# The router by token tile in plain fp32, tile 1's low half behind the one-hot rows, and split gates for the slots, in a two-layer trunk with a mixture of experts

**Trace summary.** How to read it: one execution, slowest core, us unless ns; L and a number is a source line. 1 busy time by engine, 2 the same in 40 slices (tenths; PEclk the granted TensorE clock), 3 DMA queues, 4 the chain that set the end, 5 groups by cost and what they waited for, 6 DMA issues and landing times.

```text
span 818.9 us, 12438 instructions
## 1 busy us (share of the span) xinstructions
PE 747.8 (91%) x5004; PEld 601.7 (73%) x5004; DVE 403.6 (49%) x703; ACT 279.4 (34%) x480; POOL 46.1 (6%) x88
## 2 busy tenths in 40 slices
PE   4998889999898989999899888999998989899992
PEld 4987777789787966555499678878897888655551
DVE  4774975664537512111558388548444582121125
ACT  4455343435424111111334552434544231111111
POOL 3400000000004100000010000001000000000000
PEclk8999999999999999999999999999999998999996
DMA  8981224584329259999974231356641651799971
GB/s 279 349 280 52 79 69 160 186 275 140 122 65 398 57 206 364 417 415 415 323 259 141 104 104 52 103 195 216 207 158 49 253 210 51 269 396 415 416 302 54
DMA packets 62529, 176.13 MB, mean 215 GB/s; under 512 B 3856, under 2 KB 37056, under 8 KB 53248
## 3 DMA queue, kind: packets, MB, share of 16 engines
q1 hardware_dynamic: 57856, 162.80, 54.2%
q0 software_dynamic: 4032, 12.24, 4.5%
q10 hardware_dynamic: 576, 0.20, 0.1%
HBM read 174.18 MB, written 1.05 MB: 214 GB/s over the span
## 4 chain that ended last, share of the span: by engine, by line
PE 71%; DVE 15%; DVEq 4%; issue 4%; ACT 4%; DMA 1%; POOL 0%; ACTq 0%; POOLq 0%; SPq 0%
PE ring L1818 14%; PE ring L1851 7%; PE quad L1452 5%; PE quad L1454 5%; PE quad L1453 5%; PE ring L1452 5%; PE ring L1454 5%; PE ring L1453 5%; PE quad L1863 4%; DVE w_lo L889 3%; PE ring L1725 2%; PE ring L1704 2%; PE quad L1768 1%; DVE x_lo L914 1%; PE quad L1769 1%
## 5 line engine op out<-in xcount | busy, mean ns | idle before, releaser
L889 DVE TENSOR_TENSOR w_lo<-raw,w_hi 128x1024 fp32r<-128x1024 f32 (+1 forms) x116 | 132.8, 1185 | 90.6 <-ACT w_hi L619 88.0
L1452 PE MATMUL ring<-x_hi,w_hi 128*128 128x256 f32 x480 | 141.8, 295 | 15.2 <-DVE x_lo L914 5.2
L619 ACT CAST w_hi<-raw 128x1024 fp32r<-128x1024 f32 (+1 forms) x116 | 112.2, 1018 | 81.7 <-PE quad L1454 73.7
L1453 PE MATMUL ring<-x_lo,w_hi 128*128 128x256 f32 x480 | 138.5, 289 | 0.0
L1454 PE MATMUL ring<-x_hi,w_lo 128*128 128x256 f32 x480 | 138.4, 288 | 0.0
L1452 PEld LDWEIGHTS ring<-x_hi,w_hi 128*128 128x128 f32 x480 | 95.0, 198 | 20.1 <-issue 10.6
L1453 PEld LDWEIGHTS ring<-x_lo,w_hi 128*128 128x128 f32 x480 | 95.2, 198 | 0.5 <-issue 0.5
L1454 PEld LDWEIGHTS ring<-x_hi,w_lo 128*128 128x128 f32 x480 | 94.9, 198 | 0.0
L637 ACT ACTIVATE arena<-ring 128x512 f32<-128x512 f32 (+1 forms) x68 | 36.6, 567 | 78.0 <-PE ring L1454 64.2
L1818 PE MATMUL ring<-raw,x_slots 128*64 128x256 f32 x448 | 56.6, 410 | 4.4 <-ACT arena L837 4.4
L1379 DVE TENSOR_TENSOR y_lo<-ring,y_hi 128x512 fp32r<-128x512 f32 x32 | 22.1, 692 | 72.9 <-ACT y_hi L844 72.9
(11 more groups left out here) (294 smaller groups left out, 1306.8 us busy)
## 6 DMA issues: line engine op xcount, KB each, us to landing
raw<-in_moe_w_gate SPq DMA_DIRECT2D x20, 1024.0 KB, 5.9
raw<-in_moe_w_up SPq DMA_DIRECT2D x16, 1024.0 KB, 8.5
w_raw<-in_moe_w_up SPq DMA_DIRECT2D x16, 1024.0 KB, 10.7
w_raw<-in_moe_w_down SPq DMA_DIRECT2D x16, 1024.0 KB, 10.2
raw<-in_w_in SPq DMA_DIRECT2D x14, 1024.0 KB, 11.3
raw<-in_moe_w_down SPq DMA_DIRECT2D x12, 1024.0 KB, 9.6
raw<-in_xattn_wk SPq DMA_DIRECT2D x8, 1024.0 KB, 6.0
raw<-in_w_out SPq DMA_DIRECT2D x8, 1024.0 KB, 5.0
```

What stands on the lines that cost most here:

```text
L619: nc.scalar.copy(unit_slot(u, 0, n)[:, s], raw[:, SLOT[u], s]).then_inc(hi_done, 1)
L889: low = nc.vector.tensor_tensor(unit_slot(u, 1, n)[:, s], raw[:, SLOT[u], s], unit_slot(u, 0, n)[:, s].bitcast(F32), ALU.subtract)
L1452: mm(out, a_hi, b_hi, start=first, stop=False)
L1453: mm(out, a_hi, b_lo, start=False, stop=False)
```

**Timings so far.**

| what | before |
|---|---|
| median of three runs | 823.14 us |
| the profiled execution, its own time | 820.59 us |
| the profiled execution, span from first to last instruction | 818.9 us |
| TensorE busy | 747.8 us (91%) |
| VectorE busy | 403.6 us (49%) |
| ScalarE busy | 279.4 us (34%) |
| chain that ended last, by engine | PE 71%, DVE 15%, ACT 4%, DMA 1% |
| granted TensorE clock, mean of the span | 0.967 |
| granted TensorE clock, each stretch between 252.0 and 286.0 us | 1.00 |
| DMA, 307 to 389 us (slices 16 to 19 of 40) | 364 to 417 GB/s |

**Reference program.**

```python
def route_gates(xt, router_w, router_b):
    n_tok = xt.shape[0]
    scores = jax.nn.sigmoid((xt @ router_w).astype(jnp.float32))
    sel = scores + router_b.astype(jnp.float32)
    group_score = jnp.sum(lax.top_k(sel.reshape(n_tok, N_GROUPS, EXPERTS_PER_GROUP), TOP_K)[0], axis=-1)
    best_group = jnp.argmax(group_score, axis=-1)
    in_group = (jnp.arange(N_EXPERTS) // EXPERTS_PER_GROUP)[None, :] == best_group[:, None]
    _, idx = lax.top_k(jnp.where(in_group, sel, -jnp.inf), TOP_K)
    w = jnp.take_along_axis(scores, idx, axis=-1)
    w = w / jnp.sum(w, axis=-1, keepdims=True)
    return jnp.sum(jax.nn.one_hot(idx, N_EXPERTS, dtype=jnp.float32) * w[..., None], axis=1)

def grouped_moe(x, router_w, router_b, w_gate, w_up, w_down):
    ...
    for e in range(N_EXPERTS):
        h = jax.nn.silu(xt @ w_gate[e]) * (xt @ w_up[e])
        out = out + gates[:, e:e + 1] * (h @ w_down[e])
    return out.reshape(bsz, s_len, d)

def reference(...):
    ...
    for l in range(DEPTH):
        h = hybrid_mixer(x, ...)
        x = layer_norm(ALPHA * x + h, ln1_g[l], ln1_b[l])
        h = memory_cross_attention(x, mem, ...)
        x = layer_norm(ALPHA * x + h, ln2_g[l], ln2_b[l])
        h = grouped_moe(x, router_w, router_b, moe_w_gate[l], moe_w_up[l], moe_w_down[l])
        x = layer_norm(ALPHA * x + h, ln3_g[l], ln3_b[l])
    return x
```

**Modification.** The logits are computed for each tile of 128 tokens by itself, in eight plain fp32 products with the transposed rows as the stationary factor and 16 columns, so that they come out with the tokens on the rows; the copy and the turning back are gone. The transposed rows are copied once, unsplit (`xT`), three banks by ScalarE and one by VectorE. Tile 0's logits and exponential stand ahead of tile 1's transposes. On VectorE the low half of tile 0's rows stays ahead of the scores; that of tile 1 is made in two parts behind the first one-hot rows. The first gather takes the products in an order by chunk in which those that need tile 1's low half come last. The gates are halved and split into a high and a low half (`half_gates`), brought to the slots by single-pass products with four columns, and added there. The router's own weights are no longer split in the prologue. The core of the diff:

```diff
@@ -96,8 +96,7 @@
     jobs += [("cpt0", "act")]
     for i in range(4):
         jobs += ([(f"cpt{i + 1}", "act")] if i < 3 else []) + [(f"cpv{i}", "act")]
-    jobs += [(f"xc{i}", "dve") for i in range(4)]
-    jobs += [("rt0", "act"), ("rt1", "act")]
+    jobs += [("xc0", "act"), ("xc1", "act"), ("rt0", "act"), ("xc2", "act"), ("xc3", "dve"), ("rt1", "act")]
     jobs += [(f"gb{i}", "act") for i in range(8)]
     return jobs
@@ -178,6 +177,7 @@
         x_hi = sb("x_hi", [P, DC, SEQ], F32R)
         x_lo = sb("x_lo", [P, DC, SEQ], F32R)
         x_slots = nc.alloc_sbuf_tensor_at("x_slots", [P, 2, DC, SEQ], F32, offset=X_HI)
+        xT = x_slots[:, 0, :, :]
         mem_kT = sb("mem_kT", [P, T * D])
         Y_HI = -(-nc.sbuf_base // 32) * 32
         y_hi = sb("y_hi", [P, YC, SEQ], F32R)
@@ -201,8 +201,7 @@
         minus_half = sb("minus_half", [P, 4])
         order = sb("order", [P, PER_GROUP, PER_GROUP])
         pinv = sb("pinv", [P, 2, PAD + 1])
-        rw = sb("rw", [P, 3 * P], F32R)
-        rw_hi, rw_lo = (rw[:, i * P:(i + 1) * P].rearrange("p (c e) -> p c e", c=DC) for i in range(2))
+        rw = sb("rw", [P, DC, E])
         rb = sb("rb", [P, E])
         ms = sb("ms", [P, 4])
         rs = sb("rs", [P, 4])
@@ -218,6 +217,7 @@
         minus_mean = sb("minus_mean", [P, 1])
         about_mean = sb("about_mean", [P, 1])
         gates = sb("gates", [P, T, E])
+        half_gates = sb("half_gates", [P, T, PAIRS, 4], F32R)
         before = sb("before", [P, P])
         slots = sb("slots", [P, EXPERT_SLOTS])
         place = sb("place", [P, T, E])
...
@@ -696,8 +693,6 @@
                     nc.scalar.activation(rope_cos[:], ang[:, 2, :], ACT.Sin)
                     nc.scalar.activation(rope_sin[:], ang[:, 3, :], ACT.Sin)
                     act.drain().then_inc(rope_sined, 1)
-                    act.wait_ge(rw_full, 16)
-                    nc.scalar.copy(rw_hi, rwraw).then_inc(rwhi, 1)
                 move("cq", l, cT[:, 0:2, :], bank2("cq"), unit=0)
                 ahead(0)
                 ahead(1)
@@ -794,14 +789,24 @@
                 ahead(U_O + 1)
 
                 norm_stats(1, l)
-                x_high("xc", l)
-                for t in range(T):
+                def turned_x(j):
+                    t, c = j // 2, 4 * (j % 2)
+                    move(f"xc{j}", l, xT[:, c:c + 4, t * P:(t + 1) * P], bank(f"xc{j}").rearrange("p (a b) -> p a b", a=4))
+
+                def logits_exp(t):
+                    act.wait_ge(misc_ready, misc_done(f"rt{t}", l))
+                    nc.scalar.activation(rt[:, 1, t, :], bank(f"rt{t}")[:, 0:E], ACT.Exp, scale=-1.0).then_inc(act_emptied, 1)
+
+                def rows_high(t):
                     nc.scalar.copy(xn_hi[:, t], X[:, t, :].rearrange("p (q c) -> p c q", c=DC)).then_inc(xn_hi_done, 1)
-                move("rt0", l, logitsT, bank("rt0")[:, 0:SEQ])
-                act.wait_ge(misc_ready, misc_done("rt1", l))
-                nc.scalar.activation(rt[:, 1], bank("rt1")[:, 0:SEQ].rearrange("p (t e) -> p t e", t=T)[:, :, 0:E],
-                                     ACT.Exp, scale=-1.0).then_inc(act_emptied, 1)
-
+
+                turned_x(0)
+                turned_x(1)
+                rows_high(0)
+                logits_exp(0)
+                turned_x(2)
+                rows_high(1)
+                logits_exp(1)
 
                 def layer_end():
...
@@ -1258,12 +1260,16 @@
                 for i in range(2):
                     ahead(U_O + i)
                 layer_norm(1, l, unit_used, used(U_O + 3, l))
-                x_low("xc", l, 3)
-                for t in range(T):
+                dve.wait_ge(misc_ready, misc_done("xc3", l))
+                nc.vector.tensor_copy(xT[:, 4:8, P:2 * P], bank("xc3").rearrange("p (a b) -> p a b", a=4)).then_inc(dve_emptied, 1)
+
+                def rows_low(t, chunks):
                     dve.wait_ge(xn_hi_done, l * T + t + 1)
-                    last = nc.vector.tensor_tensor(xn_lo[:, t], X[:, t, :].rearrange("p (q c) -> p c q", c=DC),
-                                                   xn_hi[:, t].bitcast(F32), ALU.subtract)
-                last.then_inc(xn_lo_done, 1)
+                    nc.vector.tensor_tensor(xn_lo[:, t, chunks, :],
+                                            X[:, t, :].rearrange("p (q c) -> p c q", c=DC)[:, chunks, :],
+                                            xn_hi[:, t, chunks, :].bitcast(F32), ALU.subtract).then_inc(xn_lo_done, 1)
+
+                rows_low(0, slice(0, DC))
 
 
                 dve.wait_ge(act_emptied, emptied("rt1", l))
@@ -1318,6 +1324,13 @@
                 nc.vector.reciprocal(grp[:, 0, 10:12], grp[:, 0, 8:10])
                 dve.drain()
                 nc.vector.tensor_tensor(gates[:], weight, view(grp[:, 0, 10:12], [[1, T], [0, E]]), ALU.mult)
+                dve.drain()
+                of_pairs = gates[:].rearrange("p t (j e) -> p (t j) e", e=2)
+                halves = half_gates[:].rearrange("p t j e -> p (t j) e")
+                nc.vector.tensor_scalar(halves[:, :, 0:2], of_pairs, 0.5, None, ALU.mult)
+                dve.drain()
+                nc.vector.scalar_tensor_tensor(halves[:, :, 2:4], of_pairs, 0.5, halves[:, :, 0:2].bitcast(F32), ALU.mult,
+                                               ALU.subtract)
                 dve.drain().then_inc(gates_ready, 1)
@@ -1340,6 +1353,8 @@
                     dve.drain().then_inc(slots_ready, 1)
 
                 one_hot(0)
+                rows_low(1, slice(0, DC // 2))
+                rows_low(1, slice(DC // 2, DC))
                 nc.vector.tensor_scalar(fits[:], grp[:, 0, 12:13], float(EXPERT_SLOTS), None, ALU.is_le)
                 dve.drain().then_inc(fits_ready, 1)
                 for q in range(1, E // PER_GROUP):
@@ -1386,8 +1401,13 @@
                     dve.wait_ge(slot_gated, l + 1)
                     for e in range(2):
                         rows = of_pair(e)
-                        nc.vector.tensor_scalar(slot_gates[rows, :], ring[rows, 3, 0:E].rearrange("p (j e) -> p e j", e=2)[:, e, :],
-                                                0.5, None, ALU.mult)
+                        parts = ring[rows, 3, 0:2 * E].rearrange("p (j e) -> p e j", e=4)
+                        nc.vector.tensor_copy(slot_gates[rows, :], parts[:, e, :])
+                    dve.drain()
+                    for e in range(2):
+                        rows = of_pair(e)
+                        parts = ring[rows, 3, 0:2 * E].rearrange("p (j e) -> p e j", e=4)
+                        nc.vector.tensor_tensor(slot_gates[rows, :], parts[:, 2 + e, :], slot_gates[rows, :], ALU.add)
                     dve.drain()
                     gather_move(2)
                     hidden(0)
@@ -1493,17 +1513,17 @@
                 for _ in range(n):
                     mm(o[:, 0:P], ident[:], ident[:], start=True, stop=True)
 
-            def transpose_x(name, l, n):
-
-                for j in range(4):
+            def transpose_x(name, l, n, tiles=range(T)):
+
+                for j in (2 * t + i for t in tiles for i in range(2)):
                     t, c0 = j // 2, 4 * (j % 2)
                     if name == "mt":
                         pe.wait_ge(mem_full, l * 16 + 16)
                     elif l == 0 and n == 0:
                         pe.wait_ge(start_full, 16 * T)
                     else:
-                        if n != 1 and j % 2 == 0:
-                            keep_busy(f"{name}3", l, ((19, 6) if n else (12, 14))[t])
+                        if n == 0 and j % 2 == 0:
+                            keep_busy(f"{name}3", l, (12, 14)[t])
                         pe.wait_ge(x_ready, l * (3 * T) + (n * T + t + 1))
                     o = free(f"{name}{j}", l)
                     for c in range(4):
@@ -1728,22 +1748,27 @@
                 for i in range(4):
                     pe.wait_ge(y_ready, l * 11 + (8 + i))
                     into_quad(y_hi, y_lo, 2 * i, 2, U_O + i, l, i == 0, i == 3)
-                transpose_x("xc", l, 2)
-                keep_busy("rt0", l, 4)
+                def logits(t):
+
+                    o = free(f"rt{t}", l)
+                    for k in range(DC):
+                        r = mm(o[:, 0:E], xT[:, k, t * P:(t + 1) * P], rw[:, k, :], start=k == 0, stop=k == DC - 1)
+                    r.then_inc(misc_ready, 1)
+
+                keep_busy("xc2", l, 19)
+                transpose_x("xc", l, 2, (0,))
+                keep_busy("xc2", l, 4)
+                if l == 0:
+                    pe.wait_ge(rw_full, 16)
+                pe.wait_ge(act_emptied, emptied("xc1", l))
+                logits(0)
+                transpose_x("xc", l, 2, (1,))
+                keep_busy("rt1", l, 3)
+                pe.wait_ge(act_emptied, emptied("xc2", l))
                 pe.wait_ge(dve_emptied, emptied("xc3", l))
-
-                o = free("rt0", l)
-                for k in range(DC):
```

(64 more changed lines are left out.)

**Outcome.** The edit saved 1.7% of the run time.

The changed kernel takes 809.42 us, the median of four runs (807.4 to 810.23), against 822.47 us for the kernel before beside it. The ratio is 0.9834, with a 95% interval from 0.9807 to 0.9861: faster by 13 us. The profiled execution took 807.4 us, with a span of 805.7 us against 818.9.

A forecast was written before the change was run, and what follows sets the result against it. One serial chain was taken to set the pace where the change acts. Its terms, 2.9 - 0.6 + 2.2 = 4.5 us a layer, gave 9 us for two layers: 814 us predicted, between 809.5 and 819.5 us.

The forecast's parts named there:

- The low half ahead of the scores: VectorE, routing of each layer: with only tile 0's low half (2.1 us) ahead, the scores start 3.2 us earlier.
- The scores' start: First layer's routing, VectorE: scores start at about 263.8 us instead of 267.03.
- The logits of a tile: TensorE, ahead of the scores: eight plain fp32 products with few columns, 0.22 us each, take about 1.8 us.
- The fillers: TensorE behind the logits: 52 passes in 5.97 us end at 269.3 us, a little late, so 2.9 us are kept.
- The two operations for the split gates: VectorE, ahead of the place numbers: 0.31 us for one with its drain, 0.6 us given back for both.
- The late low half behind the one-hot rows: VectorE: tile 1's low half takes 2.1 us while TensorE has twelve products not needing it; no stall expected.
- The split products: TensorE's gate products: 16 single-pass products instead of 32 passes halve 4.51 us, 2.2 us saved a layer.
- a risk of the change: Each layer's gather: narrow products bring the granted clock to 1.2 GHz, time near 832 us; no separate chance given.
- The rival by which the weights' transfers keep half of the gain: Experts: the weights' DMA, near its ceiling, keeps half of the gain; a weaker form, no separate chance given.

**Why the prediction had the direction and the mechanism, and missed in the clock.**

**The main cause.** The change takes 13.05 us off (822.47 to 809.42). 10.0 us of it are a shorter serial chain between the second layer norm and the experts, 5.0 us in each of the two layers: the scores start 3.8 us sooner, the gate products take 1.77 us instead of 3.56, and about 0.5 us is given back. That leaves 3 us by subtraction. In the profiled executions such a remainder goes with falls of TensorE's clock to the 1.2 GHz level, and they show where: before, the clock was at 1.2 GHz for 3.4 us among the first layer's experts and for 6.8 us in and behind the second layer's gate products, which cost 1.6 and 3.3 us there; after, it stayed at 2.4 GHz in both places, with 2.0 us lost elsewhere (1.5 of them in a fall at 115 us, ahead of the first layer's routing). That the clock also makes the 3 us between the medians is likely, and not shown.

**The low half ahead of the scores.** The prediction said that VectorE's low halves hold the scores back, and that only tile 0's must stay ahead. It holds. With tile 1's low half put back ahead of the scores the changed kernel took 812.08 us, 2.7 us more, and the scores started 1.5 us later in each layer. The other 2.3 us of the 3.8 come from the rest of the new order, by which VectorE begins the low halves 2.0 us sooner. The scores' start, forecast at 263.8 us with tile 1 ready at 258.96, came 4.3 us behind tile 1 where 4.8 was forecast. The logits of a tile, eight plain fp32 products put at 1.8 us, took 1.8 and 1.9 us for the two tiles.

**The fillers.** The prediction saw that the fillers behind the logits end a little after the scores' need, and kept 2.9 us of 3.2. Measured from the first transpose to the counts it is 3.5 us in the first layer and 3.1 in the second. So the fillers, the products that only keep TensorE busy, now set the pace by about 0.6 us a layer: with tile 1's low half put back, the stage from scores to counts shrank from 5.2 to 4.6 us.

**The two operations for the split gates.** The prediction charged 0.6 us a layer. Added to the kernel before, where VectorE is the last, they cost 0.44 us. In the changed kernel they cost 0.38 us in the first layer and nothing in the second (2.76 and 2.38 us from the counts to the gather, against 2.38 in both with plain gate products), since VectorE has the fillers' 0.6 us in hand. This term was too large by 0.2 to 0.6 us a layer.

**The late low half behind the one-hot rows.** The prediction expected no stall in the gather. The two gathers took 7.58 and 7.67 us, against 7.59 before: none.

**The split products.** The prediction put 2.2 us a layer on them, half of 4.51 us. In their own passes they give 1.79 us (32 passes in 3.56 us become 16 in 1.77). The 4.51 us came from the second layer, where the clock fell within the products; at 2.4 GHz it is 3.56. So this term carried some clock without saying so. That its excess of 0.4 us made up for part of the terms that were sized too cautiously is luck.

**The step that failed.** The prediction said that the granted clock is at the 2.4 GHz level where the change acts, so its sum has no term for time won back from the clock. It named the clock only as a risk of the change: the narrow products would bring it down in the gathers. That did not come, the clock was at 1.00 there after. The level was taken from the first layer, 252 to 286 us. In the second layer of the same trace the gate products ran at a mean clock of 0.76 and the first experts at 0.62, and 32 expert passes took 5.84 us instead of 3.60. The serial chain's own terms came to 5.0 us a layer where 4.5 were forecast, 10.0 against 9; the other 3 us go, as far as the profiled executions show, with the clock, which the sum put at nothing. So the time came 0.08 us below the stated range.

Three runs bear on whether the gate products themselves bring the clock down. With the split gates alone the kernel before got 7.6 us faster (ratio 0.9895, 0.9874 to 0.9915), of which 2.7 us are direct. The changed kernel with plain gate products took 815.14 us, 5.7 us more, of which 3.2 us are direct (3.58 of passes less 0.4 of VectorE's operations), and its clock fell right behind them in one layer; its interval still reaches down to 810.4 us, so its median alone proves nothing. With the split products run twice the profiled execution fell behind them in both layers, but the median, 812.6 us, was that of the work alone. In the profiled executions of all six kernels, no fall came in or right behind a stretch of 1.77 us (six stretches), and four came with stretches of 3.56 us or more (six stretches). That is a link, found in few stretches.

The Trainium skill, "TensorE: Matmul & The Clock Gate", section "What's actually happening", says that the clock is gated by how busy TensorE has been, and that activity releases the throttle. The trace agrees in part. Behind a 2.2 us wait of TensorE in the first layer before, the mean clock was 0.67 over the next 5.2 us; behind the same wait after, it was 1.00. And ahead of the falls at the gate products the engine was recorded busy without a gap, with products of 2 or 4 columns. A busy share of 100% in the profile was thus no sign that the clock would hold.

**What stays open.** The fall among the first layer's experts, before at 301 us, stands behind the 2.2 us wait of TensorE that both kernels have, and after it came only in the second layer. The split gates alone show it in both layers. This part, 1.6 us in the profiled pair, can't be laid to the change. Falls also come and go in code that the change leaves as it was: the six profiled executions reach the first transpose of the first routing at 255.4 to 259.8 us, with mean clocks of 0.96 to 0.98 over the first 250 us. So one profiled pair can't size the clock's part.

The mean granted clock of every execution says more. It was 0.961 to 0.968 in the seven executions of the kernel before beside the experiments and 0.970 to 0.976 in four of the changed one. An estimate from these (twice the missing share of the span, as only the two levels occur) is 59 us at 1.2 GHz before and 44 after; it is 47 us with the split gates alone in the kernel before, and in the changed kernel 50 us with plain gate products and 51 with the split ones twice. So fewer falls go with the split gates, and some go with the rest of the change. What each is worth in time is not settled: beyond the direct gain the split gates gave 4.9 us in the kernel before and 2.5 in the changed one, and twice the split products cost nothing beyond their work. That the fall is brought on by the narrow products, and not by where they come to lie in time, was not tested by moving them.

**DMA.** The rival by which the weights' transfers keep half of the gain did not come: from the first to the last scatter both kernels take 76.75 us, and 1% of the chain is DMA.

**What to carry to other kernels.**

Read the granted clock in each repetition of a stage before using its rows: a long duration in one layer and a short one in the other can be a clock and not a cost, as the 5.84 and 3.60 us of the same 32 passes were. And compare the mean clocks of all executions before a few microseconds are put down to a change. On a serial stretch between two large stages, order each engine's work by what the other engines need next; here about 2.7 us came from moving one subtraction behind the rows that someone waited for. Once such a chain is short, fillers tuned for the old chain can become the pace: after the change they ended 0.6 us late in each layer.

**What the runs showed of the hardware.**

A pass of TensorE with 128 stationary columns costs about the same however few columns stream: 0.111 us with 2 columns (32 in 3.56 us), 0.111 with 4 (16 in 1.77), 0.112 with 16 (from start to start of the logits' passes), and 0.119 with 256 in the gather (32 in 3.80). So the price of these small products is the number of passes, not their moving columns: a plain fp32 product takes two of them and a single-pass one half of that. The Trainium skill, "TensorE: Matmul & The Clock Gate", section "Step-by-step: what each phase is for", says that the time of loading the stationary operand scales with its number of columns; the trace agrees in direction, with load records of 0.19 us for 128 columns and 0.137 us for the experts' 64.

The clock can fall behind gapless but narrow work: in three of six cases 3.56 us of such passes was followed by 32 expert passes in 5.3 us instead of 3.6, that is 1.7 us lost, as much as the gate products' whole direct saving in a layer. In a fourth the fall came within them, and in two there was none.
